# Value matmuls issued ahead of score matmuls in the neighbourhood-attention loop of an encoder trunk

### What does this kernel compute?

```python
def one_row(r):
    rs = jnp.clip(r - wr // 2, 0, rows - wr)
    k_blk = lax.dynamic_slice_in_dim(kg, rs, wr, axis=2)[:, :, :, kcol]
    v_blk = lax.dynamic_slice_in_dim(vg, rs, wr, axis=2)[:, :, :, kcol]
    q_row = lax.dynamic_index_in_dim(qg, r, axis=2, keepdims=False)
    s = jnp.einsum('bhjqd,bhrjkd->bhjqrk', q_row, k_blk).astype(jnp.float32)
    ...
    s = jnp.where(mask, s + bias, -1e30)
    p = jax.nn.softmax(s, axis=(-2, -1)).astype(v.dtype)
    return jnp.einsum('bhjqrk,bhrjkd->bhjqd', p, v_blk)
```

### Which lines change?

In each step of the loop, the value matmuls of tiles T-4 and T-3 are issued on TensorE ahead of the score matmuls of tiles T and T+1 instead of behind them. Each keeps its waits, and the order on every other engine stays as it was.

```diff
@@ -2617,10 +2617,10 @@
                 if 0 <= T - 3 < tiles:
                     turn_probs(R_ROW + T - 3)
                 filler(T)
+                if 0 <= T - 4 < tiles:
+                    pair_values(T - 4)
                 if T < tiles:
                     pair_scores(T)
-                if 0 <= T - 4 < tiles:
-                    pair_values(T - 4)
                 if 0 <= T - 2 < tiles:
                     turn_probs(R_ROW + T - 2)
                 filler(T + 1)
```

### What did one profiled run look like?

One profiled execution on the slowest core, in us unless ns is written; L12 is line 12 of the kernel. 1 busy time (PEld: TensorE's weight loads), 2 busy tenths in 40 slices (PEclk: granted clock), 3 DMA queues, 4 the chain that ended last, 5 costly groups with the idle time before them and its releaser, 6 DMA issues.

```text
span 2302.5 us, 32169 instructions
## 1 busy us (share of the span) xinstructions
PE 2245.8 (98%) x11948; PEld 1840.5 (80%) x11948; DVE 1227.9 (53%) x2065; ACT 902.1 (39%) x1793; POOL 1074.2 (47%) x777
## 2 busy tenths in 40 slices
PE   7999999999999999999999999999999999999998
PEld 6788888888788888888879867767878888888886
DVE  4644444546654444577753255555575444347767
ACT  5531111256223333344654345554642333334443
POOL 4112222467988888400234322313789888780000
PEclk9999999999999999999999999999999999999999
DMA  5121111342343323553353434243523433338334
GB/s 215 46 83 46 47 46 46 129 167 108 115 132 138 110 96 110 214 213 95 107 178 102 138 91 103 68 129 120 193 81 131 159 103 108 103 103 327 97 96 156
DMA packets 138573, 279.11 MB, mean 121 GB/s; under 512 B 34531, under 2 KB 55602, under 8 KB 136370
## 3 DMA queue, kind: packets, MB, share of 16 engines
q1 hardware_dynamic: 138418, 277.05, 36.2%
HBM read 207.80 MB, written 69.23 MB: 120 GB/s over the span
## 4 chain that ended last, share of the span: by engine, by line
PE 87%; DVE 3%; POOL 2%; ACT 1%; issue 1%; DMA 1%; SPq 0%; DVEq 0%; POOLq 0%; ACTq 0%
PE PS L2114 26%; PE PS L2116 26%; PE PS L2115 26%; PE PS L2396 2%; PE PS L2583 2%; PE PS L2601 2%; PE PS L2504 1%; POOL wlo L827 1%; DVE SB L1851 1%; PE PS L2429 1%; PE PS L2492 1%; PE PS L2384 1%; POOL rstd L856 0%; PE PS L2517 0%; PE PS L2516 0%
## 5 line engine op out<-in xcount | busy, mean ns | idle before, releaser
L2114 PE MATMUL PS<-AOP,OPS 128*128 128x512 f32 x1216 | 474.3, 390 | 5.1 <-DVE AOP L1666 3.2
L2116 PE MATMUL PS<-AOP,OPS 128*128 128x512 f32 x1216 | 473.5, 389 | 0.0
L2115 PE MATMUL PS<-AOP,OPS 128*128 128x512 f32 x1216 | 473.4, 389 | 0.0
L827 POOL TENSOR_TENSOR wlo<-stage,whi 128x1024 fp32r<-128x1024 f32 (+1 forms) x88 | 207.8, 2366 | 407.5 <-ACT whi L1057 407.2
L880 POOL TENSOR_TENSOR OPS<-TW,OPS 128x512 fp32r<-128x512 f32 x176 | 260.8, 1497 | 77.3 <-ACT OPS L1143 77.3
L2114 PE MATMUL PS<-aT,whi 128*128 128x512 f32 (+1 forms) x672 | 273.7, 407 | 7.3 <-DVE bdK L1917 3.6
L2114 PEld LDWEIGHTS PS<-AOP,OPS 128*128 128x128 f32 x1216 | 228.3, 188 | 54.4 <-POOL OPS L880 4.0
L2116 PEld LDWEIGHTS PS<-AOP,OPS 128*128 128x128 f32 x1216 | 228.3, 188 | 47.5
L2115 PEld LDWEIGHTS PS<-AOP,OPS 128*128 128x128 f32 x1216 | 228.4, 188 | 47.1
L2116 PE MATMUL PS<-aT,wlo 128*128 128x512 f32 (+1 forms) x672 | 261.4, 389 | 0.0
L2115 PE MATMUL PS<-aT,whi 128*128 128x512 f32 (+1 forms) x672 | 260.5, 388 | 0.0
(11 more groups left out here) (213 smaller groups left out, 4062.4 us busy)
## 6 DMA issues: line engine op xcount, KB each, us to landing
stage<-in_w SPq DMA_DIRECT2D x100, 512.0 KB, 3.8
hidden_scratch<-HT SPq DMA_DIRECT2D x154, 256.0 KB, 2.2
SRAW<-hidden_scratch SPq DMA_DIRECT2D x154, 256.0 KB, 2.6
stage<-in_wpack SPq DMA_DIRECT2D x76, 512.0 KB, 3.3
BW<-in_w SPq DMA_DIRECT2D x16, 1024.0 KB, 8.0
h_scratch<-Hb SPq DMA_DIRECT2D x24, 512.0 KB, 3.2
Hb<-h_scratch SPq DMA_DIRECT2D x24, 512.0 KB, 6.0
cat_scratch<-OC SPq DMA_DIRECT2D x14, 512.0 KB, 3.0
```

The lines of the kernel that those rows point to most:

```text
L827: pool.tensor_tensor(wlo[:, slot, cols], stage[:, slot, cols], whi[:, slot, cols].bitcast(F32), ALU.subtract)\
L2114: pe.matmul(dst, stat[0], mov[0], start=start, stop=False, skip_group_check=onto)
L2115: pe.matmul(dst, stat[0], mov[1], start=False, stop=False, skip_group_check=onto)
L2116: return pe.matmul(dst, stat[1], mov[0], start=False, stop=stop, skip_group_check=onto)
```

### How fast was the old version?

| what | us or share |
|---|---|
| median of 3 runs (2304.31 to 2306.68) | 2304.83 |
| the profiled execution: its time, its span | 2304.31, 2302.5 |
| TensorE matmuls busy | 2245.8, 98% |
| TensorE weight loads busy | 1840.5, 80% |
| VectorE busy | 1227.9, 53% |
| ScalarE busy | 902.1, 39% |
| GpSimd busy | 1074.2, 47% |
| TensorE's share of the chain that ended last | 87% |
| score matmuls (L2583): first and last start | 1325.4, 1565.5 |
| value matmuls (L2601): first and last start | 1334.3, 1574.7 |

### Faster or slower?

Slower: a run takes 0.73% more time than it did.

The changed kernel took 2321.49 us (median of 4 runs, 2320.88 to 2322.83) against 2304.57 us for the kernel before on the same chip: 16.9 us slower, ratio 1.0073 with a 95% interval of 1.006 to 1.0085. The profiled execution took 2323.73 us with a span of 2321.9 us, 19.4 us more than the span of before. It lies 2.2 us above the median, so what is read from this profile adds up to somewhat more than the loss in the median.

What follows compares the result with a forecast made beforehand. TensorE, almost without a gap, was taken as the bound, with the later softmax costing waits: 3.5 us behind GpSimd plus 0.5 drain, less about 1, so 2304.8 + 3 = 2307.8 us. It predicted 2307.5 us, between 2302.5 and 2313.

Steps and rivals of the forecast that it cites:

- TensorE's own groups would cost the same in either order: Score and value matmuls trading places in 46 steps: TensorE's sum unchanged, weight-load hiding shifting some hundredths of a us per step.
- The strongest way to a faster kernel: GpSimd's work doesn't shift; score waits and 0.1 us per step of exposed weight loads vanish: 2299.5 us; faster by over 0.2%: 0.13.
- an ordinary step loses nothing: Ordinary loop step: the transposes' 1.19 us of slack behind VectorE's normalisation shrinks to about 0.3 us, nothing lost.
- seldom wait: Value matmuls, started earlier, rarely wait, as their probabilities were evicted before or during the filler; no loss counted.
- the waits behind GpSimd: Once per head, transposes wait for a normalisation ending behind GpSimd's subtraction; each may grow 0.7 us, 5 x 0.7 = 3.5 us.
- The drain at the end: End of the loop: the drain may lose another 0.5 us.
- The 1 us said to come back: A few waits of the scores for the maximum before, now hidden behind values, give back about 1 us.

### Why was the prediction wrong?

The changed kernel took 16.9 us more. The main cause is that the scores, issued 0.85 us later behind the filler, start the whole softmax 0.85 us later, while the evictions and the last pair of heads had less room than that. A kernel with TensorE's order of before, in which only VectorE's maximum waited until the values were done, took 2325.78 us against 2304.74: the delay by itself costs 21.0 us when it is 1.07 us long, as it was there. At the changed kernel's delay some 15.5 us of that would be left (an estimate, from the growth of the ordinary steps in both traces: 3.3 us instead of 8.8). The earlier place of the values adds a smaller part, some 2.5 us by the traces: five waits of 0.51 us that the run with the delay alone does not have.

1. **That TensorE's own groups would cost the same in either order was right.** In the chains of waits the values take 0.85 us and the scores 0.77 us (360 keys) before and after. The strongest way to a faster kernel, 0.1 us per step of weight loads no longer exposed, did not happen. Late weight loads went from 46 to 2 at the scores, but from 9 to 79 at the transposes. (The working of this way, 2304.8 less 1 and 4.6 us, gives 2299.2 and not 2299.5 us; nothing hangs on it.)

2. **That an ordinary step loses nothing was the step that failed.** The forecast took the slack of the transposes from one of their two inputs, VectorE's normalisation, which had 1.19 us to spare and kept enough. The other, ScalarE's eviction of the transposes before them, had 0.47 us to spare before the weight load, and it stands behind the delayed exponential in ScalarE's queue. It came 0.7 us later behind the filler (3.29 us for 2.61), the weight load lost its lead of 0.2 us over its matmul, and the transposes took 0.47 us of TensorE instead of 0.33. The 24 ordinary steps grew by 3.3 us in all where the forecast had nothing. With the eviction put ahead of the exponential the changed kernel took 2316.46 us, 5.0 us less, and its ordinary steps stopped growing; the same edit in the kernel before made no measurable difference (2305.94, ratio 1.0005). The Trainium skill, "TensorE: Matmul & The Clock Gate", section "Architectural detail: the array is 16× 32×32, not 1× 128×128", says that ScalarE's and VectorE's queues are strictly first in, first out; the trace agrees, as the eviction, whose input was there since 1439.76, began at 1440.49, when the exponential was through.

3. **That the values "seldom wait" was wrong as well.** In one step of each pair ScalarE has 2.3 us of other work between the softmax pieces (1.20 and 1.08 us). Before, the eviction that the values need ended at 1427.98, about 0.8 us before the second half of the values ran. The change took this slack from both ends: the values came 0.77 us earlier behind the filler and the eviction later. TensorE waits 0.51 us there, and the step grew by 0.87 us, five times in the kernel, 4.3 us in all. This is the largest part of the loss outside the last pair. Moving the 2.3 us of ScalarE's work one tile on gave nothing (2321.27 us), because the growth went from this step to the next, where a normalisation then took 1.73 us beside GpSimd's 2.39 us subtraction.

4. **That the waits behind GpSimd grow was right in kind and too large in size.** The forecast gave 0.7 us to each of five waits, one per head. There are four such steps, one in each of four pairs of heads, and the other two of the six waits lie in the last pair, where GpSimd's subtraction is released by ScalarE's weight split. In the first of the four the transposes' wait went from 0.30 to 0.66 us, and such a step grew by 0.34 to 0.38 us, 1.5 us in all instead of 3.5. GpSimd's subtraction came 1.47 us later by the timeline (1372.26 for 1370.79), but the filler of that step had itself ended 1.11 us later, so only 0.36 us were left to wait. The normalisation started later but took 1.82 us instead of 2.31, as in both kernels it ended just behind GpSimd's subtraction. The Trainium skill, "SBUF — State Buffer", section "SBUF: two separate sides", describes a pair of ports that GpSimd and a VectorE operation in a two-port mode (or with two SBUF inputs) take as an exclusive lock, the loser blocking fully. The trace agrees in the times, though it does not show the mode: the normalisation, 0.39 to 0.41 us elsewhere, ended at 1373.36 before, right behind GpSimd's end at 1373.18.

5. **The drain at the end, forecast at 0.5 us, was mis-sized more than tenfold.** The forecast looked at the few last tiles, but the loss is in the whole last pair of heads, 16 tiles, where the filler is the output projection. With thin filler the chain of scores, maximum, exponential, eviction and transposes is itself the longest path, 2.6 us of which TensorE works only at the two ends. With scores first, 0.85 us of values ran beside it; with values first, they stand ahead of it. With the swap in these steps alone the kernel took 2309.74 us, 5.4 us more than before; with the swap in all other steps alone 2315.32, 10.6 us more. The two add up to 16.0 of the 16.9 us. Of the 5.4 us a part, not measured by itself, belongs to the lower clock told of below.

6. **The 1 us said to come back, from scores that no longer wait for a maximum, is not seen as a gain.** Those waits (1.0 us, two of them, both in the last pair) did go, but the values that now stand there wait for evictions instead.

What stays open: at the start of the last pair the profile after shows a granted clock of 0.5, the lower level of 1.2 GHz, for some 9 us. Five of the matmul groups in the chain there take 2.4 us more than at the full clock (scores 1.27 for 0.70, values 0.91 for 0.57, transposes 0.64 for 0.47, two filler groups 1.63 and 1.29 for 0.93 and 0.69). The profiles of all six kernels with a delayed softmax have a stretch of lower clock there (0.50 to 0.78 in its lowest 5 us), and the two without it have none, so it is probably a consequence of the change and a part of the last pair's loss; what exactly makes the clock fall was not isolated. It is not the main cause: eight runs of the changed kernel whose mean granted clock was 0.997 took 2320.03 to 2321.76 us, and four of the kernel before at the same mean clock took 2302.95 to 2304.55, some 16 us less. That the eviction's place brings 5.0 us is shown by runs; how the rest divides between the steps of VectorE's, ScalarE's and GpSimd's other work is read from the traces alone.

### What carries over to other kernels?

In a software pipeline whose TensorE is full, the order of groups within a step sets when the other engines start: here scores issued 0.85 us later delayed maximum, exponential and eviction by 0.7 to 0.9 us. Before moving a group, take the slack of each thing that its consumers wait for, the reuse of a buffer or bank too, in each kind of step: the ordinary one, the one with an engine's extra work, and the stretch where the filler is thin. The faster order here puts first the group that feeds the longest chain, and behind it the group whose inputs have long been ready.

### What did the hardware show that was not expected?

- A semaphore that comes just in time for the matmul was already late for its weight load. TensorE was never idle in the ordinary steps, yet each lost about 0.14 us (0.07 to 0.22), since the load of the transposes started 0.03 us ahead of its matmul instead of 0.23. Such losses show in no TensorE gap, only in the rows of the weight loads: 32 instead of 8 idle times before a load of transposes behind filler, and 1 with the eviction put ahead. The 47 such idle times behind the scores cost nothing, so the count alone does not tell the loss.
- The granted clock fell to one half after the change and not before, although the kernel before had TensorE less busy at the same place. In the changed kernel TensorE was busy 1.21 of the 3 us from 1538 to 1541, and the granted clock fell in the last of them; in the kernel before it was busy 0.72 of the 3 us from 1532 to 1535, and the clock stayed at 1.00. The table by stretch (PE, PEld, DVE, ACT and POOL busy, PEclk, DMA share, GB/s), first of before, then of after:

```profile
1530.00:1535.00 5.00, 2.16 (x35) 1.30 (x35) 3.76 (x10) 2.91 (x10) 2.36 (x1) 1.00 0.63 206
```

```profile
1535.00:1540.00 5.00, 3.68 (x44) 2.31 (x42) 2.04 (x6) 2.02 (x6) 0.00 (x0) 1.00 0.48 139
1540.00:1545.00 5.00, 4.02 (x37) 2.24 (x35) 3.71 (x11) 1.73 (x6) 2.35 (x1) 0.57 0.54 179
1545.00:1550.00 5.00, 2.83 (x9) 2.23 (x9) 1.88 (x6) 2.53 (x9) 0.00 (x0) 0.50 0.00 0
```

The Trainium skill, "TensorE: Matmul & The Clock Gate", section "What's actually happening", describes two states of this clock, 1.2 and 2.4 GHz, the lower one after idling; the rows show both levels (1.00 and 0.50).
